# The norm weights of a matrix-memory mixer, moved from its rows into its output weights

### Which function is being tuned?

```python
def mlstm_mixer(h, w_in, b_gate, norm_g, w_out):
    ...
    ht = mlstm_chunkwise(q, k, v, i_pre, f_pre)
    mu = jnp.mean(ht, axis=-1, keepdims=True)
    var = jnp.mean(jnp.square(ht - mu), axis=-1, keepdims=True)
    hn = (ht - mu) * lax.rsqrt(var + A_NORM_EPS)
    hn = jnp.transpose(hn, (0, 2, 1, 3)).reshape(bsz, s, A_HEADS * A_DV) * norm_g
    y = hn * jax.nn.sigmoid(o_gate)
    return y @ w_out          # (2048 x 1024) @ (1024 x 1024)
```

### What was edited?

The norm weights are constants for each of the 1024 columns of `y`, which are the rows of the output weights, so they can be applied to either. The GpSimd stage of the matrix memory phase and its tile `ng` are left out; the gate reads the normalised rows directly. The norm weights are loaded as one column of eight values for each partition, beside the output weights. The high part of a piece is now made by two scaled copies on ScalarE instead of one copy, and the low part by two VectorE instructions (multiply by the norm weight, subtract the high part) instead of one.

```diff
@@ mlstm
-        ng = ph.sb("ng", [P, D])
...
-                sp.dma_start(ng[:, :], d["a_norm_g"][0:1, :].to_broadcast([P, D])).then_inc(c_in, 16)
...
-                pe.wait_ge(c_in, 16 * 7)
+                pe.wait_ge(c_in, 16 * 6)
...
                 def divide(c, j):
                     act.wait_ge(rden_ready, c + 1)
-                    wait_from(act, ng_done, c - 1)
+                    wait_from(act, y_ready, c - 1)
...
                 def gate(c, j):
                     dve.wait_ge(og_in[j], 8 * (c - j) + 16)
-                    dve.wait_ge(ng_done, c + 1)
-                    nc.vector.tensor_tensor(y[:, j, :], y[:, j, :], og[:, j, :], ALU.mult).then_inc(y_ready, 1)
+                    wait_from(dve, stored[j], 8 * (c - j))
+                    dve.wait_ge(hn_ready, c + 1)
+                    nc.vector.tensor_tensor(y[:, j, :], ht[:, j, :, :].rearrange("p h e -> p (h e)"), og[:, j, :], ALU.mult).then_inc(y_ready, 1)
...
-            @block.gpsimd
-            def _(pool):
-                pool.wait_ge(c_in, 16 * 7)
-
-                def norm_gain(c, j):
-                    pool.wait_ge(hn_ready, c + 1)
-                    wait_from(pool, stored[j], 8 * (c - j))
-                    nc.gpsimd.tensor_tensor(y[:, j, :], ht[:, j, :, :].rearrange("p h e -> p (h e)"), ng[:, :], ALU.mult).then_inc(ng_done, 1)
-
-                skewed(pool, [(norm_gain, -1)])
@@ MixerWeights
+            self.ng = stack.enter_context(nc.sbuf_tensor("mw0_ng", [P, self.K], F32))
...
+            sp.dma_start(self.ng[:, :], d["a_norm_g"][0].rearrange("(p k) -> p k", k=self.K)).then_inc(self.ng_in, 16)
@@ after_mixer
                         else:
+                            act.wait_ge(mw.ng_in, 16)
                             act.wait_ge(w_in[n], 16)
-                        nc.scalar.activation(ws[:, 0, rows, cut], w[:, rows, cut], ACT.Copy).then_inc(whi_ready, 1)
+                            nc.scalar.activation(ws[:, 0, rows.start, cut], w[:, rows.start, cut], ACT.Copy, scale=mw.ng[:, rows.start:rows.start + 1])
+                            rows = slice(rows.start + 1, rows.stop)
+                        nc.scalar.activation(ws[:, 0, rows, cut], w[:, rows, cut], ACT.Copy, scale=1.0 if l else mw.ng[:, rows]).then_inc(whi_ready, 1)
...
-                        v.tensor_tensor(ws[:, 1, rows, cut], w[:, rows, cut], ws[:, 0, rows, cut], ALU.subtract).then_inc(wlo_ready, 1)
+                        if l:
+                            v.tensor_tensor(ws[:, 1, rows, cut], w[:, rows, cut], ws[:, 0, rows, cut], ALU.subtract).then_inc(wlo_ready, 1)
+                        else:
+                            for k in range(rows.start, rows.stop):
+                                ins = v.scalar_tensor_tensor(ws[:, 1, k, cut], w[:, k, cut], mw.ng[:, k:k + 1], ws[:, 0, k, cut], ALU.mult, ALU.subtract)
+                            ins.then_inc(wlo_ready, 1)
```

More of the change, by code:

```diff
@@ L611, in mlstm @@
         sc_ready, num_ready, upd_ready, state_ready = (ph.sem(x) for x in ("sc_ready", "num_ready", "upd_ready", "state_ready"))
-        rden_ready, ht_ready, hn_ready, ng_done, y_ready, waited = (ph.sem(x) for x in ("rden_ready", "ht_ready", "hn_ready", "ng_done", "y_ready", "waited"))
+        rden_ready, ht_ready, hn_ready, y_ready, waited = (ph.sem(x) for x in ("rden_ready", "ht_ready", "hn_ready", "y_ready", "waited"))
         cq_ready, v_ready, std_ready = ph.sem("cq_ready"), ph.sem("v_ready"), ph.sem("std_ready")
@@ L694, in _ @@
             def _(act):
-                act.wait_ge(c_in, 16 * 7)
+                act.wait_ge(c_in, 16 * 6)
                 def weights(c, j):
@@ L732, in _ @@
                 dve.drain().then_inc(k_ready, 1)
-                dve.wait_ge(c_in, 16 * 7)
+                dve.wait_ge(c_in, 16 * 6)
                 def state(c, j):
@@ L825, in __init__ @@
         self.w_in = [stack.enter_context(nc.semaphore(f"mw{l}_w_in{n}")) for n in range(len(self.pieces))]
+        if l == 0:
+            self.ng = stack.enter_context(nc.sbuf_tensor("mw0_ng", [P, self.K], F32))
+            self.ng_in = stack.enter_context(nc.semaphore("mw0_ng_in"))
         self.gain_in = stack.enter_context(nc.semaphore(f"mw{l}_gain_in"))
@@ L831, in load @@
         sp.dma_start(self.gain[:, :], d["mod"][self.l:self.l + 1, 2 * D:3 * D].to_broadcast([P, D])).then_inc(self.gain_in, 16)
+        if self.l == 0:
+            sp.dma_start(self.ng[:, :], d["a_norm_g"][0].rearrange("(p k) -> p k", k=self.K)).then_inc(self.ng_in, 16)
         for n, (rows, cut) in enumerate(self.pieces):
```

### What does the profiler show before the change?

The page is one execution under the profiler, slowest core; times in us unless marked ns, Lnnn a source line. Parts: engine busy times, 40 slices in busy tenths (PEclk is TensorE's granted clock), DMA queues, the critical chain, the costliest instruction groups (busy, mean ns, idle before and its releaser), DMA issues. The chain is left out here.

```text
span 4481.2 us, 53701 instructions
## 1 busy us (share of the span) xinstructions
PE 3873.1 (86%) x17436; PEld 2852.8 (64%) x17436; DVE 2152.8 (48%) x4720; ACT 1408.7 (31%) x2975; POOL 591.6 (13%) x469
## 2 busy tenths in 40 slices
PE   6999795979949999995996997998996949999990
PEld 1788574868835555554885775877885735555650
DVE  5100113765545555555764333224435845555557
ACT  1222211542213333332222113225565513333334
POOL 0111000110001112213540002331000001111103
PEclk8999896989959999997998998999998959999995
DMA  8322311642229999996545533215454329999997
GB/s 292 118 94 84 132 57 53 206 162 100 86 72 388 389 390 390 391 347 219 183 141 182 170 140 116 82 51 166 148 159 166 130 88 392 388 391 389 388 336 314
DMA packets 637045, 951.05 MB, mean 212 GB/s; under 512 B 41742, under 2 KB 499358, under 8 KB 615646
## 3 DMA queue, kind: packets, MB, share of 16 engines
q1 hardware_dynamic: 581902, 772.84, 49.8%
q0 software_dynamic: 27360, 99.63, 5.8%
q10 hardware_dynamic: 27648, 76.89, 4.3%
HBM read 746.62 MB, written 202.65 MB: 212 GB/s over the span
## 5 line engine op out<-in xcount | busy, mean ns | idle before, releaser
L1496 PE MATMUL ex_gu<-ex_wgu,ex_hT 128*128 128x512 f32 x2016 | 909.3, 594 | 10.6 <-DMA ex_wgu<-in_moe_w_up_dram 7.0
L1496 PEld LDWEIGHTS ex_gu<-ex_wgu,ex_hT 128*128 128x128 f32 x2016 | 374.4, 191 | 386.4 <-issue 376.3
L1623 DVE TENSOR_TENSOR ex_wds<-ex_wd,ex_wds 128x2048 fp32r<-128x2048 f32 x126 | 288.8, 2292 | 247.1 <-ACT ex_wds L1556 247.1
L1514 PE MATMUL ex_acc<-ex_wds,ex_aT 128*128 128x512 f32 x1512 | 384.9, 403 | 7.7 <-DVE ex_aT L1619 7.7
L2078 PE MATMUL pvo_mm<-pvo_ws,pvo_hT 128*128 128x512 f32 x1536 | 358.6, 394 | 22.3 <-POOL pvo_hT L2227 19.0
L2078 PEld LDWEIGHTS pvo_mm<-pvo_ws,pvo_hT 128*128 128x128 f32 x1536 | 290.6, 190 | 84.2 <-POOL pvo_hT L2227 19.9
L1514 PEld LDWEIGHTS ex_acc<-ex_wds,ex_aT 128*128 128x128 f32 x1512 | 277.9, 190 | 65.4 <-DVE ex_aT L1619 8.1
L971 PE MATMUL am_acc<-am_ws,am_yT 128*128 128x512 f32 x1152 | 295.1, 411 | 19.7 <-issue 15.0
L1571 ACT ACTIVATE ex_sg<-ex_gu 128x256 f32<-128x256 f32 x126 | 48.3, 383 | 831.7 <-PE ex_gu L1496 831.7
L2078 PE MATMUL pq_mm<-pq_ws,pq_hT 128*128 128x512 f32 x1152 | 268.9, 394 | 31.6 <-POOL pq_hT L2227 31.6
L2078 PE MATMUL pk_mm<-pk_ws,pk_hT 128*128 128x512 f32 x1152 | 277.1, 399 | 18.6 <-DVE pk_hT L2200 10.5
(11 more groups left out here) (328 smaller groups left out, 5653.9 us busy)
## 6 DMA issues: line engine op xcount, KB each, us to landing
ex_wgu<-in_moe_w_gate_dram SPq DMA_DIRECT2D x126, 1024.0 KB, 8.9
ex_wgu<-in_moe_w_up_dram SPq DMA_DIRECT2D x126, 1024.0 KB, 12.2
ex_wd<-in_moe_w_down_dram SPq DMA_DIRECT2D x126, 1024.0 KB, 7.1
ybuf_scratch<-ex_y ACTq DMA_DIRECT2D x126, 512.0 KB, 7.7
mod_w<-in_ada_w_dram SPq DMA_DIRECT2D x12, 2048.0 KB
pv_m_w<-in_ada_w_dram SPq DMA_DIRECT2D x16, 1536.0 KB, 7.8
vo_scratch<-pvo_vo SPq DMA_DIRECT2D x16, 1024.0 KB, 3.9
x_scratch<-am_x SPq DMA_DIRECT2D x32, 512.0 KB, 3.1
```

Source lines behind the costliest of these rows:

```text
L1496: ins = nc.tensor.matmul(gu[j][:, :, :], hT[:, j, k, :], wgu[:, jw, k, :, :], start=(k == 0), stop=(k == KD - 1))
L1514: ins = nc.tensor.matmul(acc[half][:, :], aT[:, hi_a, k, :], wds[:, j, hi_w, k, half * CH:(half + 1) * CH], start=(k == 0 and n == 0), sto ...
L1623: nc.vector.tensor_tensor(wds[:, j, 1, :, :], wd[:, j, :, :], wds[:, j, 0, :, :], ALU.subtract).then_inc(wlo_ready, 1)
```

### How long did it take before?

| | |
|---|---|
| runs | 4490.3, 4489.18, 4477.66 us; median 4489.18 us |
| profiled execution | 4482.99 us, its span 4481.2 us |
| PE, DVE, ACT, POOL busy | 86%, 48%, 31%, 13% of the span |
| granted TensorE clock, mean | 0.921 of full speed |
| matrix memory phase | gates at 807.7 to 975.4 us for 16 chunks |
| GpSimd's multiplication by `ng` | 16 times, 2.35 us each, 37.7 us in all |

### Did it help?

About level: a run takes 0.32% less time than it did.

The changed kernel takes 4471.4 us (median of 20 runs, 4466.67 to 4480.11) where the kernel before takes 4485.44 us (20 runs): a ratio of 0.9968 with a 95% interval of 0.9961 to 0.9974, so about 14 us or 0.32% faster, more than the 9 us forecast. The profiled executions have spans of 4470.0 and 4481.2 us.

The account below looks back on a forecast made before the run. The prediction took VectorE's chain of work to set the loop's chunk time of about 11.3 us. Its terms, -6 - 2.5 - 1 + 0.6, about -9 us from 4489 us, gave 4480 us, range 4468 to 4490 us.

Parts of the forecast that it names:

- GpSimd's 37.7 us of work are beside the chain: Matrix memory loop: GpSimd's 2.36 us per chunk lie beside VectorE's chain; their removal alone is worth nothing in steady state.
- A 128x4 addition is held until GpSimd ends: Loop, once per chunk: VectorE's 128x4 operation takes 0.70 us, ending with GpSimd; without GpSimd some 0.54 us should fall away.
- The loop gives 6 us: Matrix memory loop: 0.4 us saved per chunk for 15 chunks, 6 us in all.
- 0.14 us per chunk for TensorE: Loop: TensorE has little slack behind VectorE's chain, so 0.4 us per chunk was counted of some 0.54 us.
- Numerators at the slow pace: TensorE in the loop: four more slow matmul pairs per chunk, 1.9 us for 16 chunks, about 4510 us; slower had chance 0.04.
- The last gate's wait of 2.5 us goes: End of the phase: the last gate's 2.52 us wait for GpSimd goes whole, as the last store and barrier follow it.
- The load ahead of the loop, 1 us: Ahead of the loop: the load of 512 KB of equal rows goes; 1 us allowed as gain.
- The split of the weights, 0.6 us lost: Ahead of the next phase's first product: four more VectorE instructions at about 0.16 us each add 0.6 us to 4.63 us.
- The second half is hidden behind the first product: Split of the weights: the extra instructions of its second half are hidden behind the first product, so they add nothing.
- The outcome thought likeliest, faster by less than 0.3%: Whole kernel: a time within 0.3% had chance 0.69; faster by over 0.3% had 0.27, slower 0.04.

### Why was the prediction right in its direction and its causes, and too small in size?

The main cause of the 14 us is the loop: in each chunk GpSimd's 2.35 us multiplication held up a tiny instruction of VectorE that had nothing to do with it (the addition of the norm's epsilon to 128x4 values), and VectorE's chain sets the loop's period. With GpSimd's stage gone, the period fell from 11.36 to 10.87 us. Two runs show it. With GpSimd's stage kept and only that addition moved to behind GpSimd's end, the period was 10.90 us and the kernel 11 us faster than before. With the changed kernel's loop given a GpSimd multiplication whose result nobody uses, the period was 11.28 us, and the kernel only 5.5 us below the kernel before (interval 0 to 8).

Point by point:

- **GpSimd's 37.7 us of work are beside the chain.** The prediction said that their removal by itself is worth nothing in the steady state, since the gate of a chunk comes a whole step after its normalise. Right: in the run with the instruction moved, the gate still needed GpSimd's result, and the loop had a period of 10.90 us, beside 10.87 without GpSimd.
- **A 128x4 addition is held until GpSimd ends.** Right: 0.70 us before, 0.17 us after, and 0.16 us with GpSimd's stage kept and the addition behind its end. In that last run it started beside GpSimd at two chunks, and there it took 0.70 and 0.68 us. The Trainium skill, SBUF — State Buffer, section "Who interferes with whom", says that GpSimd shares one pair of SBUF ports with VectorE, that a `tensor_scalar` from SBUF to SBUF can run in a mode that takes this pair, and that the later of the two is blocked until the other's instruction has ended. The trace agrees: in the kernel before, the addition ended within 0.03 us of GpSimd's end at all 15 chunks where GpSimd was at work.
- **The loop gives 6 us.** This term was too small: it gave 9.56 us. The prediction took off 0.14 us per chunk for TensorE, but nearly all of the 0.53 us came, 0.49 per period, and twelve ordinary intervals gave 6.0 us; that the forecast's 15 chunks at 0.4 us come to the same sum is luck. The step that failed is that the prediction counted all chunks alike. At the last chunk TensorE waits for the state before its numerators start. In the kernel before and in the one with the unused GpSimd multiplication, where the addition was held ahead of this, it waited 3.22 and 3.14 us, and then the granted clock fell and the numerators took 9.4 and 9.5 us at a mean of 0.64 of full speed. In the changed kernel, in the one with the addition moved and in the one with the load of equal rows put back, where it was not held, TensorE waited 2.69 us each, and the numerators took 6.0 to 6.1 us at 1.00. That is worth about 2.8 us more than an ordinary interval gave. Numerators at the slow pace were the prediction's way to a slower kernel; here they moved to the fast side. All five traces fit a longer wait that lets the clock fall, but no run changed the wait alone, so this cause is not shown.
- **The last gate's wait of 2.5 us goes.** Right: 2.38 us between the last reciprocal and the last gate, and 0.4 us more to the next phase.
- **The load ahead of the loop, 1 us.** Right in kind, but the term was half of what it measured: the first scores start 1.95 us earlier, and putting the load back alone restored it (8.42 us from the phase's first DMA to the first scores, 6.51 without). The prediction made it an allowance and did not look at the stretch, where TensorE waits for the first keys. The kernel with the load was 2.3 us slower than the changed one, a difference within the intervals, so the size rests on the trace.
- **The split of the weights, 0.6 us lost.** Right in kind, but 1.10 us in size. The low parts of the first four pieces take 5.39 instead of 4.63 us, 0.76 rather than 0.6; the rest is mostly ScalarE, which now makes a piece's high part in two instructions, so that VectorE starts 1.37 us after ScalarE and not 1.09. The second half is hidden behind the first product, as said: the first product starts 14.4 us earlier in the changed kernel, and so do the transposes that follow the phase's first products (1016.9 us after, 1031.3 before).

Together: -1.95 - 0.83 - 9.56 - 2.38 - 0.40 + 1.10 = -14.02 us, against -9 us forecast. The 0.83 us are the first chunks ahead of the loop; that stretch took 35.5 us in the kernel before, 34.7 in the changed one, and 33.9, 34.9 and 35.5 us in the three runs (addition moved, unused multiplication, load put back), in no order that follows what was changed, so it is not put down to the change. The time of 4471.4 us lies in the stated range of 4468 to 4490 us and 8.6 us below the 4480 forecast. Of these, 3.7 us are not the change: the forecast started from 4489.18 us, the median of three runs, and 20 runs of the same kernel have 4485.44. The outcome thought likeliest, faster by less than 0.3%, was just missed: the gain is 0.32%, with an interval of 0.26 to 0.39%.

### What carries over to other kernels?

An instruction that takes four times what its size asks for is worth a look at what the other engines do when it ends: here it ended with GpSimd's, within 0.03 us, and of GpSimd's own 37.7 us off the critical path only that and the last gate's wait of 2.5 us were paid for. Where GpSimd's work can't be removed, try to move VectorE's scalar operations from SBUF to SBUF and its operations on two SBUF tiles away from it in the order of VectorE, and put operations with a PSUM input or statistics beside it: moving one instruction gave 11 of the 14 us here. And count the ends of a phase apart from its steady state: the start, the last gate and the barrier behind it gave 4.7 us at this one, and the last chunk's numerators some 3 us more.

### What did the runs show of the hardware?

- The hold goes by the kind of instruction. In the run with the addition moved, beside GpSimd's multiplication, a `scalar_tensor_tensor` with one input in PSUM took 1.13 us for four (1.12 without) and `bn_stats` on one SBUF tile 1.40 us for four (1.40 without), while the addition of four columns took up to 0.72 us in the kernel before (0.17 without).
- An operation on two SBUF tiles is held too: with the unused GpSimd multiplication in the loop, the last gate took 3.37 us instead of 1.22. The Trainium skill, SBUF — State Buffer, section "Who interferes with whom", says this of VectorE instructions with two SBUF inputs beside a GpSimd instruction that reads SBUF; the trace agrees. In the kernel before no gate met it: the last one waited for GpSimd, and the others came after its end (from 0.1 us after it near the end to 1.58 us after it in an ordinary chunk: GpSimd to 890.12, gate from 891.70).
- A wait of 3.1 to 3.2 us ahead of the last numerators went with a fall of the granted clock to a mean of 0.64 over the next 9.4 us, and one of 2.69 us with a clock of 1.00 over the numerators behind it. If the wait is the cause, which no run tested by itself, half a microsecond on VectorE cost about 3 us on TensorE.
